# The order of TensorE's score, transpose and value products in an RWKV-7 window, and a semaphore of its own for the query operand

**Profiler page.** One profiled execution on the slowest core, in us unless ns is written; L12 is line 12 of the kernel. 1 busy time (PEld: TensorE's weight loads), 2 busy tenths in 40 slices (PEclk: granted clock), 3 DMA queues, 4 the chain that ended last, 5 costly groups with the idle time before them and its releaser, 6 DMA issues. The chain is left out here.

```text
span 6625.3 us, 207679 instructions
## 1 busy us (share of the span) xinstructions
PE 5676.4 (86%) x89710; PEld 3848.0 (58%) x89710; DVE 2903.9 (44%) x6257; ACT 2226.2 (34%) x3695; POOL 1879.9 (28%) x2010
## 2 busy tenths in 40 slices
PE   5999888888888899977788885688999888888888
PEld 4555577777775455444554454544454577777774
DVE  7100256666652233145544367522300466665551
ACT  3000255555552221133322132311100355555550
POOL 4452144444441335000002631000000244444440
PEclk9999899999998999988899897899999899999998
DMA  3222101000002222122212237522112100001002
GB/s 131 98 89 84 44 31 38 32 31 31 31 31 74 103 93 81 48 85 65 62 39 99 95 93 95 126 74 84 64 65 74 43 31 31 31 31 40 35 30 80
DMA packets 191162, 420.38 MB, mean 63 GB/s; under 512 B 23968, under 2 KB 107808, under 8 KB 190752
## 3 DMA queue, kind: packets, MB, share of 16 engines
q1 hardware_dynamic: 156000, 318.38, 16.4%
q10 hardware_dynamic: 34752, 96.51, 3.6%
HBM read 308.94 MB, written 105.87 MB: 63 GB/s over the span
## 5 line engine op out<-in xcount | busy, mean ns | idle before, releaser
L382 PE MATMUL ps<-arena 128*128 128x512 f32 x4544 | 1685.2, 533 | 55.4 <-ACT arena L336 18.4
L382 PEld LDWEIGHTS ps<-arena 128*128 128x128 f32 x4544 | 862.7, 190 | 873.6 <-issue 821.9
L1949 PE MATMUL ps<-arena 64*64 64x64 f32 x35840 | 750.4, 226 | 177.0 <-issue 74.6
L158 POOL TENSOR_TENSOR arena<-arena 128x512 f32<-128x512 f32 (+1 forms) x360 | 334.3, 945 | 1704.4 <-DMA arena<-w_mod 1694.2
L1949 PEld LDWEIGHTS ps<-arena 64*64 64x64 f32 x35840 | 651.2, 138 | 249.1 <-issue 239.1
L2318 ACT COPY arena<-ps 128x512 f32<-128x512 f32 (+1 forms) x880 | 535.8, 627 | 258.0 <-PE ps L1949 203.0
L2473 POOL TENSOR_TENSOR arena<-arena 128x256 f32<-128x256 f32 (+1 forms) x320 | 288.9, 911 | 621.4 <-ACT arena L2322 276.5
L566 PE MATMUL ps<-arena 128*128 128x512 f32 (+1 forms) x1152 | 422.5, 527 | 18.2 <-ACT arena L336 18.2
L1724 ACT COPY arena<-ps 128x1280 f32<-128x1280 f32 (+1 forms) x64 | 75.0, 1172 | 962.4 <-PE ps L382 749.0
L2393 POOL MEMSET arena<- 128x1280 f32 (+5 forms) x30 | 19.3, 698 | 1332.6 <-POOLq L88 1332.6
L161 POOL TENSOR_TENSOR arena<-arena 128x256 f32<-128x256 f32 (+2 forms) x504 | 382.5, 771 | 52.0 <-issue 2.1
(11 more groups left out here) (268 smaller groups left out, 10117.4 us busy)
## 6 DMA issues: line engine op xcount, KB each, us to landing
arena<-proj SPq DMA_DIRECT2D x152, 640.0 KB, 5.0
proj<-arena ACTq DMA_DIRECT2D x80, 640.0 KB, 3.9
arena<-w_mod SPq DMA_DIRECT2D x96, 512.0 KB, 7.6
arena<-rw_w SPq DMA_DIRECT2D x68, 512.0 KB, 3.6
xres<-arena ACTq DMA_DIRECT2D x24, 640.0 KB, 6.6
arena<-na_w_in SPq DMA_DIRECT2D x24, 512.0 KB, 4.0
arena<-x SPq DMA_DIRECT2D x16, 640.0 KB, 6.9
arena<-xres SPq DMA_DIRECT2D x16, 640.0 KB, 6.6
```

Of the source, the lines that this page charges most:

```text
L158: self.nc.gpsimd.tensor_tensor(out, strip[:, c:c + n, :], self.k.cond[:, c:c + n, s:s + 1].to_broadcast([P, n, P]), ALU.mult)
L382: last = nc.tensor.matmul(k.ps[:, 3 * u + n, 0:b - a], w[:, c * P:(c + 1) * P], src[:, c, a:b], start=(c == 0), stop=(c == KT - 1))
L1949: last = PE.matmul(part_of(out, dst, hh, g, d), part(l, src, hh, g, d), rhs, start=True, stop=True)
```

**Old kernel.**

- time, median of 3: 6623.37 us (6613.25 to 6627.15)
- time of the profiled execution: 6627.15 us
- its span in the profile: 6625.3 us
- mean granted TensorE clock: 0.93 of full speed
- TensorE matmul busy (PE): 5676.4 us, 86%
- TensorE weight load busy (PEld): 3848.0 us, 58%
- VectorE busy (DVE): 2903.9 us, 44%
- ScalarE busy (ACT): 2226.2 us, 34%
- GpSimd busy (POOL): 1879.9 us, 28%

**Task.**

```python
def _rwkv7_step(state, inp):
    r, w, k, v, kk, a = inp
    sa = jnp.einsum("dbhvk,dbhk->dbhv", state, kk)
    state = (state * w[..., None, :] - sa[..., None] * (kk * a)[..., None, :]
             + v[..., None] * k[..., None, :])
    return state, jnp.einsum("dbhvk,dbhk->dbhv", state, r)
...
def _rwkv7_mixer(hc, hx, mu, w_rkvg, w0, w1, w2, a0, a1, a2, k_k, k_a, r_k,
                 ln_w, ln_b, w_out, need_ctx):
...
    kk = _head_l2norm(k * k_k, RWKV_HEADS)
    k_dir = k.astype(F32)[None] * (1.0 + (iclr - 1.0) * k_a.astype(F32))
...
    _, y = lax.scan(_rwkv7_step, s0, (shared(r), to_scan(decay), to_scan(k_dir),
                                      shared(v), shared(kk), to_scan(iclr)))
    y = y.transpose(1, 2, 0, 3, 4)
    y = y[0] + _seg_flip(y[1], n_ctx, 1)
...
def reference(x, c, ctx, ...):
...
    for i in range(DEPTH):
        kind, j = i % N_MIXERS, i // N_MIXERS
...
        hx = _rms_norm(x, norm_g[i]) * (1.0 + scale_x) + shift_x
        hc = _rms_norm(ctx, norm_g[i]) * (1.0 + scale_c) + shift_c
        if kind == 0:
            oc, ox = _rwkv7_mixer(...)
        elif kind == 1:
            oc, ox = _na_mixer(...)
        else:
            oc, ox = _s5_mixer(...)
        x = x + gate_x * ox
        if need_ctx:
            ctx = ctx + gate_c * oc
    return x
```

**Change tried.** Four things move. On TensorE the eight transposes of the KH_ and BH_ operands go ahead of the z and zt products, and the first scores of the next window go ahead of the value product that ends in w_mm. On VectorE the query operand (R_) is formed after the yz4 addition, and no longer between the state steps 1 and 2; it has its own semaphore, r_ready, for which TensorE waits ahead of the turned scores. For the first window of a tile it is formed after the variance. In the second RWKV layer 68 instead of 38 small filling matmuls run once ahead of the loop over the tiles.

```diff
--- before.py
+++ after.py
@@ -1753,7 +1753,7 @@
 BACK = (0, 4, 3, 2, 1)
 
 
-LOOP_FILL, LOOP_HOLDS = (77, 38), (0, 3)
+LOOP_FILL, LOOP_HOLDS = (77, 68), (0, 3)
 
 
 def rwkv_recur(nc, k, j, o, early):
@@ -1858,8 +1858,8 @@
         bonus_in, bonus_mm, bonus_ev, gate_sig, gated, post_sum, post_done = (sem("bonus_in", 1), sem("bonus_mm"), sem("bonus_ev"),
             sem("gate_sig"), sem("gated"), sem("post_sum"), sem("post_done"))
         y_copied = sem("y_copied", 1)
-        cum_ready, decays, betas_ready, keys_ready, kk_ready, ops_ready, r_kept, v_kept = (sem(n) for n in
-            ("cum_ready", "decays", "betas_ready", "keys_ready", "kk_ready", "ops_ready", "r_kept", "v_kept"))
+        cum_ready, decays, betas_ready, keys_ready, kk_ready, r_ready, ops_ready, r_kept, v_kept = (sem(n) for n in
+            ("cum_ready", "decays", "betas_ready", "keys_ready", "kk_ready", "r_ready", "ops_ready", "r_kept", "v_kept"))
         (x_mm, xt_mm, x2_mm, x2t_mm, x4_mm, f1_mm, m_mm, f2_mm, kv_mm, di_mm, kb_mm, z_mm, zt_mm, w_mm, z2_mm, z2t_mm,
          f3_mm, f4_mm, z4_mm, f5_mm, gh_mm, tt_mm, yq_mm) = (sem(n + "_mm") for n in
             ("x", "xt", "x2", "x2t", "x4", "f1", "m", "f2", "kv", "di", "kb", "z", "zt", "w", "z2", "z2t",
@@ -2067,12 +2067,6 @@
                 hold(k, pe)
                 step(1)
 
-                pe.wait_ge(di_ev, it + 1)
-                pe.wait_ge(m4_ev, it + 1)
-                hold(k, pe)
-                product(low[0], A0, NT, 4).then_inc(z_mm, 1)
-                product(low[1], NT, A0, 4).then_inc(zt_mm, 1)
-
                 pe.wait_ge(m3_ev, it + 1)
                 for n, kind in enumerate((KH_, BH_)):
                     for g in range(2):
@@ -2080,6 +2074,12 @@
                             last = PE.transpose(bank[4 + n][:, (g * 2 + d) * P:(g * 2 + d + 1) * P],
                                                 ops[:, kind, d, g * P:(g + 1) * P], k.ident)
                 last.then_inc(kb_mm, 1)
+
+                pe.wait_ge(di_ev, it + 1)
+                pe.wait_ge(m4_ev, it + 1)
+                hold(k, pe)
+                product(low[0], A0, NT, 4).then_inc(z_mm, 1)
+                product(low[1], NT, A0, 4).then_inc(zt_mm, 1)
 
                 states_seen(it, 2)
                 hold(k, pe)
@@ -2117,6 +2117,10 @@
                 hold(k, pe)
                 product(low[1], Yb, F, 6).then_inc(f4_mm, 1)
 
+                pe.wait_ge(yz4_ev, it + 1)
+                pe.wait_ge(kk_ready, scored + 2)
+                hold(k, pe)
+                first_scores()
                 pe.wait_ge(kv_ev, it + 1)
                 hold(k, pe)
                 for d in range(2):
@@ -2126,11 +2130,8 @@
                                 last = PE.matmul(part_of(low[3], c, hh, g, d), part(M1, c, hh, g, d), vt(HP[c], g, d, HP[hh]),
                                                  start=True, stop=True)
                 last.then_inc(w_mm, 1)
-                pe.wait_ge(yz4_ev, it + 1)
-                pe.wait_ge(kk_ready, scored + 2)
-                hold(k, pe)
-                first_scores()
                 pe.wait_ge(f4_ev, it + 1)
+                pe.wait_ge(r_ready, scored + 2)
                 hold(k, pe)
                 product(low[2], Ya, F, 7).then_inc(f5_mm, 1)
                 turned_scores()
@@ -2201,7 +2202,7 @@
                 widened(SCALE_BANK, 2, wide_post, scale_mm)
                 lora_seen(7)
                 pe.wait_ge(var_ev, e + 1)
-                pe.wait_ge(kk_ready, e * (NW2 + 1) + 1)
+                pe.wait_ge(r_ready, e * (NW2 + 1) + 1)
                 hold(k, pe)
                 first_scores()
                 turned_scores()
@@ -2573,11 +2574,8 @@
                 dve.drain().then_inc(kk_ready, 1)
 
             def operands_r(e, n):
-                dve.wait_ge(decays, e * NW2 + (n + 1))
-                if n or e:
-                    dve.wait_ge(r_kept, e * NW2 + n)
-                hold(k, dve)
                 V.tensor_tensor(ops[:, R_], raw[:, 0], both(r_, n), ALU.mult)
+                dve.drain().then_inc(r_ready, 1)
 
             def operands_keys(e, n):
                 last = pc[:, n, :].rearrange("p (c g d) -> p g c d", c=2, g=2)
@@ -2713,8 +2711,6 @@
                         finished(e)
                     if n + 2 < NW2:
                         sums_scan(e, n + 2)
-                    if more:
-                        operands_r(e, n + 1)
                     step(late, it, 2)
                     if more:
                         operands_beta(e, n + 1)
@@ -2730,11 +2726,13 @@
                         operands_kk(e, n + 1)
                     else:
                         dve.sem_inc(kk_ready, 1)
+                        dve.sem_inc(r_ready, 1)
                     dve.wait_ge(f3_mm, it)
                     dve.wait_ge(z4_mm, it)
                     hold(k, dve)
                     eyed(Ya, low[0]).then_inc(yz4_ev, 1)
                     if more:
+                        operands_r(e, n + 1)
                         mask_scores(e, n + 1)
                     if n + 2 < NW2:
                         sums_rest(e, n + 2)
@@ -2756,9 +2754,9 @@
                     kk_unit(e, c)
                 bonus(e, BONUS_BANK, 0)
                 operands_beta(e, 0)
-                operands_r(e, 0)
                 operands_kk(e, 0)
                 variance(e, VAR_BANK)
+                operands_r(e, 0)
                 bonus(e, BONUS_BANK, 1)
                 bonus(e, BONUS_BANK, 2)
                 post_inverse(e)
```

**Forecast.** TensorE was taken as nearly full in each window, waiting briefly for the engines that empty PSUM. A loss of 0.4 us in each of 80 windows, 32 us, plus 1 gave 6657 us, 8 times in 10 between 6598 and 6700.

**Effect.** New time over old: 1.0515, so slower.

| | before | after |
|---|---|---|
| time, median of 4 | 6625.26 us (6613.25 to 6629.02) | 6967.06 us (6949.81 to 6972.94) |
| ratio | | 1.0515 (95% interval 1.0491 to 1.0539) |
| span of the profiled execution | 6625.3 us | 6963.9 us |
| instruction packets (16 KB each) on queue q8 | 259 | 548 |

A forecast was written before the change was run, and what follows sets the result against it.

The forecast's parts named there:

- thirty more filling matmuls: On TensorE, ahead of the second RWKV layer's loop over the tiles: thirty more would cost about 1 us once.
- The query operand: On VectorE: its 0.68 us would go from one idle stretch into another, changing nothing.
- The first scores ahead of the value product: TensorE in each window: idle roughly 0.8 us more, waiting for VectorE's L2649; L1967 transitions released about 0.5 us later.
- The transposes: Ahead of the z products: L1949 pair 0.5 us later, perhaps 0.1 to 0.2 us won in the state-output wait.
- the prediction's 32 us: Sum over 80 windows: 0.5 us less 0.1 is 0.4 us lost in each, without the filling's 1 us.
- The other way that the prediction named: Earlier third state step removes most of the state-output wait, 48 us; late copies cost 20 us: 6595 us; faster: chance 0.22.

**Why the prediction was wrong: the filling matmuls were priced by their own time.**

**The direction.** The prediction said slower, 6657 us, within 6598 to 6700. Slower was right; the measured time is 6967 us, 5.15% above the kernel before (1.0491 to 1.0539), a loss some ten times the forecast one.

**The step that failed.** The prediction said that thirty more filling matmuls ahead of the loop over the tiles cost about 1 us once. They are the main cause of the loss. With 68 instead of 38 of them and no other edit, the kernel before took 6932 us where it takes 6607. With 38 the changed kernel took 6673 us, 66 us more than the kernel before on the same chip, where with 68 it is 342 us more: 276 of the 342 us go with the filling. The matmuls themselves are not what costs. They shift the code of TensorE's window loop, and where they put it the second layer fetched 9 packets of 16 KB anew in each of its 32 repeated windows (358 packets against 70). The layer, from the first to the last window product, took 1508.1 us, for 1222.0 with 38, and a window inside a tile 33.8 us for 24.5 in the first layer of the same run. TensorE's loads stopped in the middle of a group of like products, with 1.81 and 1.59 us of idle time that no semaphore explains.

About a third of it is the clock. In the kernel before with 68 filling matmuls, 6.8 of the 10.1 us that a window lost are idle time of TensorE, and 3.3 us are the same products taking longer: in those windows the granted clock stood at 1.2 GHz for 252.6 of 1064.4 us, with 38 for 10.2 of 741.6.

The Trainium skill, Runtime: NRT & Kernel Launch, section "Instruction fetch mechanics", has TensorE's instruction memory at 128 KiB, refilled in 16 KiB blocks of 256 instructions, which are 8 blocks. The packets of 16384 bytes, the return after 256 instructions and the 9 fetches in a window agree with it. The section also says that a taken branch whose target is not in the current window of two pages forces a fetch before execution can go on, and calls the cost of crossing a block mostly hidden. Here the traces differ: the well placed loop of some 7 blocks goes back to its start without any packet, and the badly placed one loses 10.1 us in each round.

**The query operand.** The prediction moved its 0.68 us from one idle stretch of VectorE to another and counted nothing. In its new place it runs beside GpSimd operations: beside one of 1280 columns that took 3.52 us one instance took 3.26 us for the 0.69 us it takes alone, the mean rose from 743 to 1954 ns, and the last product of the inversion chain stood behind its semaphore, r_ready, for 1.54 us. Putting it back alone took the changed kernel with 38 filling matmuls from 6673 to 6636 us, and the idle time of TensorE before the products of the chain that ends in "issue" from 132.6 to 91.9 us. The Trainium skill, SBUF — State Buffer, section "Who interferes with whom", says that a VectorE instruction with two SBUF inputs contends with a GpSimd instruction that reads SBUF; the operand is one with two, and this trace agrees.

**The first scores ahead of the value product.** The prediction had TensorE idle for about 0.8 us more in a window and let 0.5 us of that through. This was right in kind. With the operand early the wait is 1.12 us in a window (89.7 us over 80), and this order costs 40.0 us inside the tiles, 0.62 us a window. In the whole time it is 0.84%, the ratios to the kernel before being 1.0046 with it and 0.9962 without. Part of the excess may be that VectorE's operand ahead of that addition (KK_) now runs beside a GpSimd instruction as well: its median is 1098 ns for 694, in every kernel with the transposes moved. With the operand late, putting the first scores back made the kernel 18 us slower, 6691 for 6673: TensorE's idle time inside the tiles fell by 18.4 us, but it then came in one piece of 2.2 to 2.4 us in 31 of 32 windows, the third and the fourth of each tile, the clock stood at 1.2 GHz for 95.6 us inside the tiles where it had not before, and the same products took 51.7 us longer. So what this wait costs depends on the other one.

**The transposes.** The prediction had 0.1 us won in each window, 8 us, from a shorter wait for the state outputs. With the operand and the first scores both put back, that wait did fall, from 44.4 to 26.6 us in all, but the windows inside the tiles were 0.15 us longer. That kernel took 6594 us where the kernel before takes 6622, 28 us less, because some 39 us were won at the tile changes, which the prediction did not look at; there the granted clock stood at 1.2 GHz for 153.6 us instead of 245.8. It also keeps the wait for r_ready and the later operand of a tile's first window, so the gain is not shown to be the transposes', and what makes the clock stay up there remains open.

**The sum.** Without the filling, the prediction's 32 us stand against 66 measured. With the operand early it is 29 us, and that this lies so near to 32 is luck: it is made of some 55 us lost to the first scores and 28 us won, mostly at the tile changes, and not of 0.5 us lost and 0.1 us won in a window. The other way that the prediction named, 6595 us, had most of the 48 us of wait for the state outputs gone; with both put back the time is 6594 us, but only 18 us of that wait are gone. The range failed by the term of 1 us for the filling, which measured 276 us in the changed kernel and 325 us in the kernel before.

**What to carry to other kernels.**

Count the instructions of a hardware loop in blocks of 16 KB, the code ahead of it included: with this kernel's loop, 120 instructions ahead of it, run once, cost 325 us, and 256 cost nothing that can be seen. After any edit ahead of or inside such a loop, compare the packets of the instruction queue. Filling that sets where a loop lies is to be judged by that place and not by its own time.

An elementwise operation that moves into idle time of its engine has to be priced by what the other engines do in that time: here the same operation took 0.69 us or 3.26 us. A wait put ahead of work that does not need it makes that work pay too; here r_ready stands ahead of the last product, and putting it behind that product was not tried. And a change that takes idle time away can lose if it gathers what is left into one longer wait, at which the clock falls; compare the time at the lower clock, and not the idle time alone.

**What the runs showed of the hardware.**

- TensorE's loop of 1791 recorded instructions runs without a single fetch between the windows of a tile, or with 9 packets of 16 KB in each, for a shift of 120 instructions; the window grew by 10.1 us (distances inside the tiles of the kernel before with 38 and 68 filling matmuls: 741.6 and 1064.4 us over 32 windows).
- Late instructions show as "issue" idle time in the middle of a group of like instructions, 1.81 and 1.59 us in the stretch shown above.
- A 128x512 product of two SBUF tensors on VectorE took 3.26 us beside a GpSimd operation of 3.52 us, and 0.69 us alone.
- The clock was lower where instructions came late: the granted clock of the second layer was 0.89 in both kernels with 68 filling matmuls, and 0.93 to 0.96 in those with 38 or 102.
- The clock also fell without any fetch: at 27 places at which TensorE's matmuls had stood for 2.2 to 2.4 us ahead of the last product of the chain, it went to 1.2 GHz for 3.4 us.
